# Second layer's recurrent unit: the gated branch's products spread over the main branch's loop, Gelu over four groups at once

### What does this kernel compute?

```python
def rglru_scan(u, w_a, b_a, w_x, b_x, lam, h0, reverse):
    r = sigmoid(blockwise(u, w_a) + b_a)
    i = sigmoid(blockwise(u, w_x) + b_x)
    log_a = -LRU_C * r * softplus(-lam)
    a = exp(log_a)
    x_in = sqrt(-expm1(2.0 * log_a)) * i * u
    x_in = x_in.at[:, first].add(a[:, first] * h0)
    _, hs = lax.associative_scan(linear_combine, (a, x_in), axis=1, reverse=reverse)
    return hs, hs[:, last]

def rglru_mixer(hx, hc, w_in, conv_w, conv_b, ...):
    y_x, u_x = jnp.split(hx @ w_in, 2, axis=-1)
    y_c, u_c = jnp.split(hc @ w_in, 2, axis=-1)
    u_x = depthwise_conv(u_x, conv_w, conv_b)
    u_c = depthwise_conv(u_c, conv_w, conv_b)
    for d in range(2):
        h_c, h_c_final = rglru_scan(u_c, ..., h0, d == 1)
        h_x, _ = rglru_scan(u_x, ..., h_c_final, d == 1)
        hs_x = hs_x + h_x
    return (hs_x * jax.nn.gelu(y_x)) @ w_out
```

### What does the change do?

The order of the four weight chunks becomes u, y, u, y. The products of y leave the head of the stage: group j-1 is computed at the end of iteration j of the loop, and the last behind it. Four groups of y fill banks 6 and 7, and one Gelu takes all four (1024 columns): the first after the decays of iteration 5, the second behind the loop. The fifth group of y waits for the first Gelu, since it writes the same bank. VectorE writes the sum of both directions to M1 and multiplies by Gelu in three operations at the end, the last one for the last group alone.

```diff
--- before.py
+++ after.py
@@ -150,7 +150,7 @@
         nat = lambda w: w.rearrange("(k p) n -> p k n", p=P)
         evo = [chunk(nat(a["ev_w_out"][0])[:, :, 512 * n:512 * n + 512]) for n in range(2)]
         moe0_at = len(chunks)
-        odi = [chunk(rows(a["od_w_in"][0])[:, :, 512 * n:512 * n + 512]) for n in range(4)]
+        odi = [chunk(rows(a["od_w_in"][0])[:, :, 512 * n:512 * n + 512]) for n in (2, 0, 3, 1)]
         odo = [chunk(nat(a["od_w_out"][0])[:, :, 512 * n:512 * n + 512]) for n in range(2)]
         moe1_at = len(chunks)
 
@@ -1726,7 +1726,7 @@
         UC, HH = ([obuf(4 + 2 * q + n) for n in range(2)] for q in range(2))
         coef, ncoef = small[:, 225:241], small[:, 48:64]
         lw = [cut(gates, 16 * n, 16) for n in range(4)]
-        od = {n: sem("od_" + n) for n in ("bd_in", "y", "gelu", "u", "conv", "ga", "gates", "decay", "iu", "ratio",
+        od = {n: sem("od_" + n) for n in ("bd_in", "gelu", "u", "conv", "ga", "gates", "decay", "iu", "ratio",
                                           "root", "scan", "lam")}
 
         def recurrent_unit():
@@ -1745,25 +1745,26 @@
 
                 @block.tensor
                 def _(pe):
-                    for c in range(2):
-                        arrived(pe, odi[c])
-                        for q in range(4):
-                            j = 4 * c + q
-                            if j >= 2:
-                                pe.wait_ge(od["gelu"], j - 1)
-                            for k in range(KD):
-                                mm = pe.matmul(PS[6 + j % 2][:, 0:HALF], view(odi[c])[:, k, P * q:P * q + P], HTt[:, k, HALF:T],
-                                               start=(k == 0), stop=(k == KD - 1))
-                            mm.then_inc(chunk_used if q == 3 else od["y"], 1)
+                    def y_product(j):
+                        i, q = odi[1 + 2 * (j // 4)], j % 4
+                        if q == 0:
+                            arrived(pe, i)
+                            if j:
+                                pe.wait_ge(od["gelu"], 1)
+                        for k in range(KD):
+                            mm = pe.matmul(PS[6 + q // 2][:, HALF * (q % 2):HALF * (q % 2) + HALF], view(i)[:, k, P * q:P * q + P],
+                                           HTt[:, k, HALF:T], start=(k == 0), stop=(k == KD - 1))
+                        if q == 3:
+                            mm.then_inc(chunk_used, 1)
 
                     def u_product(j):
-                        c, q = 2 + j // 4, j % 4
+                        i, q = odi[2 * (j // 4)], j % 4
                         if q == 0:
-                            arrived(pe, odi[c])
+                            arrived(pe, i)
                         if j >= 2:
                             pe.wait_ge(od["conv"], j - 1)
                         for k in range(KD):
-                            mm = pe.matmul(PS[j % 2][:], view(odi[c])[:, k, P * q:P * q + P], HTt[:, k, :], start=(k == 0), stop=(k == KD - 1))
+                            mm = pe.matmul(PS[j % 2][:], view(i)[:, k, P * q:P * q + P], HTt[:, k, :], start=(k == 0), stop=(k == KD - 1))
                         mm.then_inc(chunk_used if q == 3 else od["u"], 1)
 
                     u_product(0)
@@ -1779,18 +1780,15 @@
                             for kind in range(2):
                                 mm = pe.matmul(PS[2 + 2 * (s % 2) + kind][:], BD[:, 16 * kind + 8 * d + j, :], UC[j % 2], start=True, stop=True)
                             mm.then_inc(od["ga"], 1)
+                        if j:
+                            y_product(j - 1)
+                    y_product(KJ - 1)
 
                 @block.scalar
                 def _(act):
                     act.activation(lw[0], lam, ACT.Abs).then_inc(od["lam"], 1)
                     act.wait_ge(od["lam"], 1)
                     act.activation(lw[0], lw[0], ACT.Exp, scale=-1.0).then_inc(od["lam"], 1)
-                    for j in range(KJ):
-                        if j % 4 == 3:
-                            act.wait_ge(chunk_used, odi[j // 4] + 1)
-                        else:
-                            act.wait_ge(od["y"], 3 * (j // 4) + j % 4 + 1)
-                        act.activation(GY[:, j, :], PS[6 + j % 2][:, 0:HALF], ACT.Gelu_apprx_tanh).then_inc(od["gelu"], 1)
                     act.wait_ge(od["lam"], 3)
 
                     def gate(s):
@@ -1800,6 +1798,11 @@
                             act.wait_ge(od["scan"], s - 3)
                         act.activation(RR[s % 4], PS[2 + 2 * (s % 2)][:], ACT.Sigmoid, bias=gbias[:, n:n + 1])
                         act.activation(II[s % 4], PS[3 + 2 * (s % 2)][:], ACT.Sigmoid, bias=gbias[:, 16 + n:17 + n]).then_inc(od["gates"], 1)
+
+                    def gelu(c):
+                        act.wait_ge(chunk_used, odi[1 + 2 * c] + 1)
+                        act.activation(GY[:, 4 * c:4 * c + 4, :], PSA[:, 3072:4096].rearrange("p (j n) -> p j n", n=HALF),
+                                       ACT.Gelu_apprx_tanh).then_inc(od["gelu"], 1)
 
                     def decay(s):
                         n = 8 * (s % 2) + s // 2
@@ -1819,6 +1822,9 @@
                             root(2 * j - 1)
                         decay(2 * j)
                         decay(2 * j + 1)
+                        if j == 5:
+                            gelu(0)
+                    gelu(1)
                     root(2 * KJ - 2)
                     root(2 * KJ - 1)
 
@@ -1849,7 +1855,7 @@
                     def conv(j):
 
                         if j % 4 == 3:
-                            dve.wait_ge(chunk_used, odi[2 + j // 4] + 1)
+                            dve.wait_ge(chunk_used, odi[2 * (j // 4)] + 1)
                         else:
                             dve.wait_ge(od["u"], 3 * (j // 4) + j % 4 + 1)
                         if j >= 2:
@@ -1883,8 +1889,10 @@
                         DV.link(dve.tensor_tensor_scan(back(HH[1], 0), back(AA[y], 0), back(II[y], 0), 0.0, ALU.mult, ALU.add))
                         dve.tensor_tensor_scan(back(HH[1], 1), back(AA[y], 1), back(II[y], 1), HH[1][:, 0:1], ALU.mult, ALU.add).then_inc(od["scan"], 1)
                         dve.wait_ge(od["scan"], 2 * j + 2)
-                        DV.link(dve.tensor_tensor(HH[0][:, HALF:T], HH[0][:, HALF:T], HH[1][:, HALF:T], ALU.add))
-                        DV.link(dve.tensor_tensor(M1[:, j, :], HH[0][:, HALF:T], GY[:, j, :], ALU.mult))
+                        DV.link(dve.tensor_tensor(M1[:, j, :], HH[0][:, HALF:T], HH[1][:, HALF:T], ALU.add))
+
+                    def times_gelu(lo, hi):
+                        DV.link(dve.tensor_tensor(M1[:, lo:hi, :], M1[:, lo:hi, :], GY[:, lo:hi, :], ALU.mult))
 
                     conv(0)
                     for j in range(KJ):
@@ -1894,7 +1902,12 @@
                             scans(j - 1)
                         ratio(2 * j)
                         ratio(2 * j + 1)
+                    dve.wait_ge(od["gelu"], 1)
+                    times_gelu(0, 4)
+                    dve.wait_ge(od["gelu"], 2)
+                    times_gelu(4, KJ - 1)
                     scans(KJ - 1)
+                    times_gelu(KJ - 1, KJ)
 
 
         replicate()
```

### What did one profiled run look like?

How to read it: one execution, slowest core, us unless ns; L and a number is a source line. 1 busy time by engine, 2 the same in 40 slices (tenths; PEclk the granted TensorE clock), 3 DMA queues, 4 the chain that set the end, 5 groups by cost and what they waited for, 6 DMA issues and landing times. The chain is left out here.

```text
span 2289.8 us, 31323 instructions
## 1 busy us (share of the span) xinstructions
PE 1945.8 (85%) x10961; PEld 1053.7 (46%) x10962; DVE 857.1 (37%) x2010; ACT 455.3 (20%) x842; POOL 408.3 (18%) x417
## 2 busy tenths in 40 slices
PE   5996878687988999999999957985799899999993
PEld 2443434344444554555555523632545455555551
DVE  2026262626482322322333317297522233232332
ACT  0114141424011111111111101283111111111110
POOL 0003030303011121222222212020112122222121
PEclk9998999998889999999999978997799999999997
DMA  9105172514345999999999936312579999999974
GB/s 307 49 37 167 44 287 90 185 44 186 116 161 202 342 385 371 377 370 355 380 375 376 366 149 259 95 37 78 199 260 393 385 397 383 374 381 364 377 283 165
DMA packets 157595, 581.05 MB, mean 254 GB/s; under 512 B 29552, under 2 KB 55408, under 8 KB 116928
## 3 DMA queue, kind: packets, MB, share of 16 engines
q1 hardware_dynamic: 130560, 517.63, 59.9%
q0 software_dynamic: 25216, 40.17, 5.1%
q10 hardware_dynamic: 1728, 22.02, 2.3%
HBM read 580.47 MB, written 51.07 MB: 276 GB/s over the span
## 5 line engine op out<-in xcount | busy, mean ns | idle before, releaser
L1254 POOL DMA_INDIRECT A<-token_rows,half x128 | 135.1, 1055 | 924.8 <-DVE half L1247 923.6
L1281 PE MATMUL PS<-W,A 128*64 128x256 f32 x2176 | 265.0, 398 | 27.0 <-DMA W<-in_exp_w_down 15.7
L1302 DVE SCALAR_TENSOR_TENSOR A<-A,PS 64x256 f32<-64x256 f32 (+1 forms) x128 | 61.6, 481 | 583.9 <-ACT A L1447 583.9
L1298 PE MATMUL PS<-W,A 128*64 128x512 f32 (+1 forms) x768 | 233.2, 597 | 0.0
L1283 PE MATMUL PS<-W,A 128*128 128x512 f32 x448 | 204.2, 609 | 24.3 <-DMA W<-in_exp_w_down 15.7
L1281 PEld LDWEIGHTS PS<-W,A 128*64 128x64 f32 x2176 | 177.5, 143 | 95.3 <-issue 26.9
L1447 ACT ACTIVATE A<-PS 64x256 f32<-64x256 f32 (+1 forms) x128 | 48.5, 379 | 705.7 <-PE PS L1281 403.2
L1269 PEld LDWEIGHTS PS<-ident,A 64*128 64x128 f32 (+1 forms) x1024 | 124.0, 198 | 97.6 <-issue 97.6
L1481 DVE COPY A<-PS 64x512 f32<-64x512 f32 (+1 forms) x128 | 88.6, 693 | 164.0 <-PE PS L1298 164.0
L1283 PEld LDWEIGHTS PS<-W,A 128*128 128x128 f32 x448 | 84.7, 194 | 124.9 <-issue 115.7
L1269 PE MATMUL PS<-ident,A 64*128 64x64 f32 (+1 forms) x1024 | 140.7, 278 | 0.0
(11 more groups left out here) (297 smaller groups left out, 2439.4 us busy)
## 6 DMA issues: line engine op xcount, KB each, us to landing
W<-in_exp_w_gate SPq DMA_DIRECT2D x96, 1024.0 KB, 8.2
W<-in_exp_w_up SPq DMA_DIRECT2D x96, 1024.0 KB, 11.1
W<-in_exp_w_down SPq DMA_DIRECT2D x96, 1024.0 KB, 17.6
W<-in_ada_w SPq DMA_DIRECT2D x24, 2048.0 KB, 7.5
HT<-in_exp_w_gate SPq DMA_DIRECT2D x32, 1024.0 KB, 7.3
HT<-in_exp_w_up SPq DMA_DIRECT2D x32, 1024.0 KB, 10.1
A<-in_exp_w_down SPq DMA_DIRECT2D x32, 1024.0 KB, 17.4
W<-in_ev_w_in SPq DMA_DIRECT2D x24, 512.0 KB, 7.5
```

The lines of the kernel that those rows point to most:

```text
L1254: return pool.indirect_dma_start(XG[o][0:sl, :], None, hd, bass.IndirectOffsetOnAxis(ap=IX[q][0:sl], axis=0), bounds_check=n_tok - 1, oob_ ...
L1281: mm = pe.matmul(PS[g][64 * n:64 * n + 64, 0:HID], x, w[:, n, k, :], start=(k == 0), stop=(k == KD - 1))
L1298: mm = pe.matmul(y, HX[o][:, sl * m:sl * m + sl], wd[:, m, 512 * n:512 * n + 512], start=(m == 0), stop=(m == 1))
```

### How fast was the old version?

| what | us |
|---|---|
| median of 3 runs | 2291.22 |
| lowest to highest | 2289.64 to 2292.33 |
| profiled execution | 2291.65 |
| its span | 2289.8 |

### What was predicted before the run?

TensorE was to bound the changed loop at 13.75 us a group. The last convolution near 1536.0 instead of 1547.44, then about 32.8 us instead of 26.7, gave 5.3 us gain: 2286.0 us, within 2282.5 to 2290.0.

### Did it help?

The edit hardly moved the run time (-0.32%).

| what | before | after |
|---|---|---|
| median us | 2291.22 (7 runs) | 2283.96 (7 runs) |
| lowest to highest | 2289.57 to 2292.33 | 2281.57 to 2284.91 |
| ratio, 95% interval | | 0.9968 [0.9956, 0.9979] |
| span of the profiled execution | 2289.8 | 2282.3 |
| stage from its first product to VectorE's last | 146.8 | 139.9 |

The changed kernel is faster by 7.3 us, 0.3%, which is clear of the spread of the runs. The timeline of TensorE after the change answers to the earlier trace rows; its columns are start, length, engine, line, operation, count and, in brackets, the idle time before it with its releaser. L1767 is u, L1781 the gates, L1755 is y.

A forecast was written before the change was run, and what follows sets the result against it.

The forecast's parts named there:

- The head: Start of the stage: the loop begins 27.4 us earlier; whatever runs first pays some 2.1 us of slow clock.
- The loop: Groups of the loop: 6.87 us for u, 3.43 for gates, 3.45 for y make 13.75; TensorE sets the pace.
- The wait for the Gelu: Fifth y group, behind iteration 5's ScalarE work: TensorE idle 11.5 us, then a slow restart of 1.9 us.
- The feared case: After the long idle time the clock stays low: y and u(7) cost 10.3 us more, about 2294; slower had 0.04.
- Two terms on ScalarE: ScalarE's path to the y group behind the first Gelu: gates' table load within 7.9 us; Gelu estimated at 1.3 us.
- The tail: From the last convolution's start to the stage's end: about 32.8 us instead of 26.7, through last gates, second Gelu and multiplications.
- the next stage merely passes the gain on: Behind this stage: the next stage starts when this one ends and passes on its gain of 5.3 us.
- What the prediction took for work: Loop before the change: VectorE busy 38.92 of 40 us sets about 12.6 us a group; the product leaving is 0.42 us.

### Why was the prediction right, and what it did not see?

**Main cause.** In the trace, moving the products of y off the head of the stage brought the second convolution 27.3 us nearer to the stage's start (43.5 to 16.1 us). Of this 20.5 us were given back: 1.9 in the loop up to the start of the seventh of eight convolutions, 13.5 in the one group where TensorE waited for the first Gelu, and 5.1 behind the last convolution. That leaves 6.9 us in the stage; the kernel as a whole went from 2291.22 to 2283.96 us. Forecast were 5.3 us less in the stage and 2286.0 for the kernel.

**The head.** That the loop could begin 27.4 us earlier was right; 27.3 was measured. The slow clock at the start is paid by whatever runs first, as forecast: y lost some 2.1 us to it before, and the first two groups of u take 16.11 us now instead of 13.90.

**The loop.** The forecast was that TensorE sets the pace with 6.87 us for u, 3.43 for the gates and 3.45 for y, 13.75 a group. That was exact: every undisturbed group of the changed kernel that holds a product of y takes 13.75 us. With half of y's products left out a group took 12.03 us, again just TensorE's work, so nothing else held the loop at 13.75.

**The wait for the Gelu.** The fifth group of y writes the bank that the first Gelu reads, and that Gelu stood behind a whole iteration of ScalarE's work. Forecast were 11.5 us of idle time and 1.9 of slow restart; the 1.9 came from the last gates of the kernel before, whose length of 5.33 us was compared with the 3.43 between two starts; compared with the usual length of 3.60 it would have been 1.73. Measured were 10.40 us of idle time, and then a group of y of 5.97 us instead of 3.62, so 2.35 of restart: the 11 us ahead of the idle time show a granted clock of 1.00, the upper level of 2.4 GHz, the first 4 us of the restart 0.50, the lower level of 1.2 GHz, and its first 8 us a mean of 0.66. The feared case, a clock that stays low through this group of y and the last group of u and costs 10.3 us, did not come: that group of u took its usual 7.03 us. The wait cost real time: with the Gelu placed one iteration earlier, where ScalarE's own wait for TensorE shrank from 2.86 to 0.52 us to make room for it, both idle time and restart are gone, the stage lasts 12.0 us less and the kernel takes 2272.77 us, 0.9909 of the kernel before [0.9890, 0.9928]. That one iteration was worth more than what the whole change had brought.

**Two terms on ScalarE were mis-sized.** The larger is the gates' table load of 1.28 us. The forecast of the wait added ScalarE's whole iteration, table load included, behind the gates' first product. In the trace this load ran from 1508.57 us on, while ScalarE still waited for TensorE, so it cost nothing; in return ScalarE waited 0.45 us for the second direction's products. The smaller is the Gelu. It was estimated at 1.3 us from an operation on 512 columns that takes a scale from memory; 1024 columns took 1.02. The Trainium skill, "ScalarE: Activation LUTs", section "What ACT_TABLE_LOAD costs", gives an operation without such operands 186 ns plus 0.833 ns a column, which makes 1.04 us as an estimate; the trace agrees with 1.02. The tail was put at 32.8 us behind the start of the last convolution and took 31.8. There too the gates' table was loaded long before they began, and the second Gelu took 1.02 us; how the missing 1.0 us divides is not shown, as the forecast did not split its 32.8. Idle time 1.1 us and tail 1.0 us shorter, restart 0.45 longer: with roundings these make the stage's gain 6.9 us instead of the 5.3 forecast.

**That the next stage merely passes the gain on was not quite so.** This is the output projection. From its first product to its first result it took 15.56 us instead of 16.94. TensorE had stood idle 19.4 us ahead of it, before 22.9. With the Gelu placed earlier the idle time was 19.4 and the same stretch 15.7; in three other kernels with 21.9 to 24.6 us it was 16.3 to 16.5. The granted clock over the same stretch goes with it: a mean of 0.83 before, 0.90 in the changed kernel and with the Gelu earlier, and 0.85 to 0.87 in the other three; clock times length is 14.0 to 14.2 us in all six. So the 1.4 us are TensorE's slower restart. That a longer idle time causes it fits only roughly, since the longest, 24.6 us, had 16.3 and not 16.9 behind it, and no run set this idle time alone.

**What the prediction took for work was partly a hold-up.** It read VectorE's 38.92 busy of 40 us as a pace of 12.6 us a group set by VectorE's work, and priced the product that left the loop at its 0.42 us. This is the step that was wrong in substance, though the sum did not rest on it, because TensorE set the new pace. In the kernel before, two of the four ratio operations of each such group took 1.64 and 1.75 us instead of 0.69, each time beside a multiplication on GpSimd. A wait that starts GpSimd only behind these operations, added to the kernel before and nothing else changed, took a group from 12.62 to 10.60 us and the kernel to 0.9959 [0.9946, 0.9971]. Writing the sums of both directions to the output tile M1 and multiplying by Gelu at the end, this part of the change alone in the kernel before, shifted the two engines apart as well: 10.36 us a group, and 0.9948 [0.9932, 0.9965]. The Trainium skill, "SBUF — State Buffer", section "Who interferes with whom", says that a VectorE instruction with two SBUF inputs contends with a GpSimd instruction that reads SBUF, and one with at most one such input, outside the 2-port modes, does not. The traces agree: the ratio operations have two SBUF inputs and stretch, while the convolution, whose other input lies in PSUM, keeps its 2.31 us in the run with the added wait, where GpSimd's pair always falls beside it. A ratio operation that already ran when GpSimd's pair began kept its 0.69 us, and the pair took 2.81 us instead of 2.50.

**The two parts of the change.** The multiplications at the end alone cut the stage from 146.8 to 137.2 us. With y's products spread on top, and the Gelu where the change has it, the stage is 139.9 us, 2.7 longer; with the Gelu one iteration earlier it is 127.9, 9.3 shorter. Only against the held-up loop did the slower pace of 13.75 us look cheap, 1.1 us a group over 12.62; over 10.36 it is 3.4. No run spread y's products and left the multiplications in the loop, so what that part does by itself is not measured. The changed kernel's trace speaks against a large share of the multiplications in its gain: VectorE waits 3.5 us in every undisturbed group for ScalarE's roots, and TensorE sets the pace.

### What carries over to other kernels?

When work is moved from the head of a stage into a loop on another engine's time, add up each engine's work a group, and then look for the one place where the moved work waits for its own buffer: here a single consumer placed behind a full iteration cost 12.0 us, and one iteration earlier it held nothing up. Before an engine's busy share is taken as its work, look at the lengths of equal operations: here the same shape took 0.69 us in one place and 1.75 in another, and the rest was a wait that went away when the other engine started later.

### What was unexpected of the hardware?

- The hold-up between VectorE and GpSimd sustained itself. Long ratios delayed the scans, ScalarE's gates waited for the scans, and so GpSimd's multiplications fell beside the next ratios again: groups of 12.63, 12.62 and 12.61 us in a row. 0.46 us less work, or one wait more on GpSimd, broke the pattern and gave 10.36 and 10.60 us. That the pattern feeds itself is read from the order of the waits; the runs show only that either small shift ends it.
- GpSimd's multiplications themselves hardly tell of it: a pair takes 2.50 us undisturbed, up to 3.10 beside the ratios, while VectorE lost 2.01 us.
